# The last tile's second down product in two column halves, with its weights kept on chip

## The diff under test

The down product of the last tile is done for positions 0 to 255 and then for 256 to 511, each with all 22 x 8 blocks. The panels of that product are loaded once: 8 of the 11 go to the buffer of the attention values, which is free by then, 3 to the ring. The norm, scale and stores of the first half are placed among the products of the second half. The second half's last channel group is added to the sums by matmuls of its own.

```diff
+NTAIL = 8
+TH = T // 2
...
-    units = stage_ffn(3, 2)
+    units = stage_ffn(3, 2)[:2 * NJ]
     last = []
     for i, x in enumerate(units):
         last += [x] + ([("LF", 3, 1, (i - 3) // 2)] if 3 <= i < 19 and i % 2 else []) + ([("PL",)] if i == 2 * NJ - 1 else [])
     out += with_norm(last, 2, 2, 32, 2)
-    out += [("LM", 3, 2), ("LR", 3, 2)] + [(k, 3, 2, c) for c in range(8) for k in ("LX", "LF")]
-    return out
+    out += [("F", n, part, 0) for n in range(8) for part in range(2)]
+    front = {3: [("FM", 0)]}
+    for c in range(8):
+        front[4 + c] = [("FX", 0, c)]
+    for i, x in enumerate([("F", n, part, 1) for n in range(8) for part in range(2)]):
+        out += front.get(i, []) + [x]
+    return out + [("FM", 1)] + [("FX", 1, c) for c in range(8)]
...
+PANEL_SLOT = []
+RING_USE = []
+for _gi, _key in enumerate(PANEL_FEED):
+    if _key[0:2] == ("D2", 3) and _key[2] < NTAIL:
+        PANEL_SLOT.append(("tail", _key[2]))
+    else:
+        PANEL_SLOT.append(("slot", len(RING_USE) % NSLOT))
+        RING_USE.append(_gi)
+RING_NO = {gi: r for r, gi in enumerate(RING_USE)}
...
+        def panel_at(gi):
+            where, i = PANEL_SLOT[gi]
+            if where == "slot":
+                return ring[i][:]
+            return VV[:].rearrange("p a h b -> p (a h b)")[:, i * 2048:(i + 1) * 2048]
+        def cols(half):
+            return slice(TH * half, TH * half + TH)
...
-                    e.wait_ge(*at("slot%d" % (gi % NSLOT), gi))
+                    e.wait_ge(*at("%s%d" % PANEL_SLOT[gi], gi))
                     here["panel"] = gi
-                return gi, ring[gi % NSLOT], (blk % 16) * 128
-            def group(unit, b, rhs, first=None, opens=True, closes=True):
+                return gi, panel_at(gi), (blk % 16) * 128
...
-                    ins = e.matmul(pbk[b][:, :], lhsT=w[:, c0:c0 + 128], rhs=rhs(i), start=(opens and i == 0), stop=(closes and i == last),
+                    ins = e.matmul(pbk[b][:, 0:width], lhsT=w[:, c0:c0 + 128], rhs=rhs(i), start=(opens and i == 0), stop=(closes and i == last),
...
+            def final_down(n, part, half):
+                unit = ("F", n, part, half)
+                if part == 0:
+                    b, before = any_bank(unit, ("resid", "F", n, half))
+                    open_bank(before)
+                else:
+                    b = bank_of[unit] = bank_of["F", n, 0, half]
+                def first(k):
+                    if (n, half) == (0, 0) and part == 1 and k >= 8:
+                        e.wait_ge(*at("hid", 3, 2, 11 + k))
+                if (n, half) == (0, 0):
+                    e.wait_ge(*at("hid", 3, 2, 10 + 8 * part))
+                group(unit, b, lambda k: hF[:, 11 * part + k, cols(half)], first, part == 0, part == 1, TH)
+            def final_sums(half):
+                rest = [(late[:, cols(half)], ("acc", "F", half, 6 + (half == 0), 0)),
+                        (late[:, T:2 * T][:, cols(half)], ("acc", "F", half, 6 + (half == 0), 1))]
+                own = [(xfc(3, 2, 7)[:, cols(half)], ("resid", "F", 7, half)), (sq(7)[:, cols(half)], ("sq", "F", half, 7))]
+                for m in range(2):
+                    b, before = any_bank(("FM", half, m), ("xc", "F", half, 7) if m == 0 else ("lnd", "F", half))
+                    open_bank(before)
+                    e.wait_ge(*at(*rest[m][1]))
+                    ins = e.matmul(pbk[b][:, 0:TH], lhsT=onesf[:], rhs=rest[m][0], start=True, stop=(half == 0), skip_group_check=(half == 1))
+                    if half == 1:
+                        e.wait_ge(*at(*own[m][1]))
+                        ins = e.matmul(pbk[b][:, 0:TH], lhsT=onesf[:], rhs=own[m][0], start=False, stop=True, skip_group_check=True)
+                    ins.then_inc(*sig("mm", "FM", half, m))
...
+            def final_square(n, half):
+                e.wait_ge(*at("resid", "F", n, half))
+                wait_free(("tb", 2 + n % 2))
+                if (n, half) != (7, 1):
+                    free["tb", 2 + n % 2] = ("acc", "F", half, max(1, n), 1)
+                e.activation(out=sq(n)[:, cols(half)], in_=xfc(3, 2, n)[:, cols(half)], func=AF.Square).then_inc(*sig("sq", "F", half, n))
...
+            def final_resid(n, half):
+                a1 = late[:, cols(half)]
+                x = xfc(3, 2, n)[:, cols(half)]
+                e.wait_ge(*at("mm", "F", n, 1, half))
+                e.wait_ge(*at("xfn", 3, 1, n))
+                e.scalar_tensor_tensor(out=x, in0=pbk[bank_of["F", n, 1, half]][:, 0:TH], scalar=0.5 * C_FFN if tanh_form(3, 2, NJ - 1) else C_FFN,
+                                       in1=x, op0=ALU.mult, op1=ALU.add).then_inc(*sig("resid", "F", n, half))
+                if (n, half) != (7, 1) and n > 0:
+                    e.wait_ge(*at("resid", "F", n, half))
+                    if n == 1:
+                        e.tensor_tensor(out=a1, in0=xfc(3, 2, 0)[:, cols(half)], in1=x, op=ALU.add).then_inc(*sig("acc", "F", half, 1, 0))
+                    else:
+                        e.wait_ge(*at("acc", "F", half, n - 1, 0))
+                        e.tensor_tensor(out=a1, in0=a1, in1=x, op=ALU.add).then_inc(*sig("acc", "F", half, n, 0))
+                if n > 1:
+                    final_add_square(half, n - 1)
+                if (n, half) == (7, 0):
+                    final_add_square(half, 7)
+            def final_centre(half, c):
+                x = xfc(3, 2, c)[:, cols(half)]
+                e.tensor_tensor(out=x, in0=x, in1=pbk[bank_of["FM", half, 0]][:, 0:TH], op=ALU.subtract).then_inc(*sig("xc", "F", half, c))
+            def final_stats(half):
+                a1, a2 = late[:, cols(half)], late[:, T:2 * T][:, cols(half)]
+                e.wait_ge(*at("msq", "F", half))
+                if half == 1:
+                    final_centre(half, 0)
+                    final_centre(half, 1)
+                e.wait_ge(*at("mm", "FM", half, 1))
+                e.tensor_tensor(out=a2, in0=pbk[bank_of["FM", half, 1]][:, 0:TH], in1=a1, op=ALU.subtract).then_inc(*sig("lnd", "F", half))
+                for c in range(2 if half == 1 else 0, 4):
+                    final_centre(half, c)
+            def final_apply(half, c):
+                x = xfc(3, 2, c)[:, cols(half)]
+                if c > 3:
+                    final_centre(half, c)
+                e.wait_ge(*at("xc", "F", half, c))
+                if c == 0:
+                    e.wait_ge(*at("rstd", "F", half, 1))
+                e.tensor_tensor(out=x, in0=x, in1=late[:, T:2 * T][:, cols(half)], op=ALU.mult).then_inc(*sig("xhat", "F", half, c))
...
-                slot = gi % NSLOT
-                if gi >= NSLOT:
-                    e.wait_ge(*at(*panel_freed[gi - NSLOT]))
+                where, slot = PANEL_SLOT[gi]
+                if where == "tail":
+                    if slot == 0:
+                        e.wait_ge(*at("mm", "PV", 3, 7, 3))
+                elif RING_NO[gi] >= NSLOT:
+                    e.wait_ge(*at(*panel_freed[RING_USE[RING_NO[gi] - NSLOT]]))
                 n = (STAGE_PANEL0[stage] + p) * 128 * 2048
                 src = wpk[n:n + 128 * 2048].rearrange("(p f) -> p f", p=128)
-                e.dma_start(out=ring[slot][:], in_=src).then_inc(*landed("slot%d" % slot, gi))
+                e.dma_start(out=panel_at(gi), in_=src).then_inc(*landed("%s%d" % (where, slot), gi))
...
-            for t in (2, 3):
+            for c in range(8):
+                store_row(2, c)
+            for half in range(2):
+                s0 = 3 * T + TH * half
                 for c in range(8):
-                    store_row(t, c)
+                    e.wait_ge(*at("xfn", "F", half, c))
+                    e.dma_start(out=oTv[:, c, s0:s0 + TH], in_=xfc(3, 2, c)[:, cols(half)]).then_inc(*landed("st%d" % c, 3, half))
             for c in range(8):
-                e.wait_ge(*at("st%d" % c, NT - 1))
+                e.wait_ge(*at("st%d" % c, 3, 1))
```

More of the change, by code:

```diff
@@ L59, in blocks_of @@
         return "D%d" % w, range(n * 22 + 11 * part, n * 22 + 11 * part + 11)
+    if kind == "F":
+        _, n, part, half = unit
+        return "D2", range(n * 22 + 11 * part, n * 22 + 11 * part + 11)
     if kind in ("K", "Q", "W"):
@@ L77, in panel_key @@
     late = unit[0] == "D" and unit[1:3] == (2, 2) and unit[3] >= 8 - HELD
-    return stage, unit[1], blocks[i] // 16, late
+    return stage, 3 if unit[0] == "F" else unit[1], blocks[i] // 16, late
 def pack_weights(inp):
@@ L417 @@
            "halo_out", "tapa", "tap", "co", "sga", "gy", "mrg", "setup", "cons", "lntab", "xca", "xcd", "xfl", "vecl", "identl", "tril", "pastl"] + \
-          ["xbl%d" % t for t in range(1, NT)] + ["xq%d" % c for c in range(8)] + ["slot%d" % i for i in range(NSLOT)] + \
+          ["xbl%d" % t for t in range(1, NT)] + ["xq%d" % c for c in range(8)] + ["slot%d" % i for i in range(NSLOT)] + ["tail%d" % i for i in range(NTAIL)] + \
```

(46 more changed lines are left out.)

## What the kernel has to compute

```python
def layer_norm(x, g, b):
    mu = mean(x, axis=-1); var = mean(square(x - mu), axis=-1)
    return (x - mu) * rsqrt(var + LN_EPS) * g + b

def swiglu(x, w_up, w_down):                    # w_up 1024 x 5632, w_down 2816 x 1024
    gate, up = split(x @ w_up, 2)
    return (silu(gate) * up) @ w_down

x = layer_norm(ALPHA * x + 0.5 * swiglu(x, ffn1_w_up, ffn1_w_down), ln1_g, ln1_b)
mix = hybrid_mixer(x, ...)                      # block-sparse attention and a short gated convolution
x = layer_norm(ALPHA * x + mix, ln2_g, ln2_b)
x = layer_norm(ALPHA * x + 0.5 * swiglu(x, ffn2_w_up, ffn2_w_down), ln3_g, ln3_b)
```

## Where the time went without the edit

| what | before |
| --- | --- |
| median of 3 runs | 1835.07 us |
| fastest run | 1834.2 us |
| span of the profiled execution (slowest core) | 1835.4 us |
| spans of its 8 cores | 1827.3 to 1835.4 us |
| PE busy (matmuls) | 1747.2 us, 95% |
| DVE, ACT busy | 58%, 40% |
| chain that ended last | PE 84%, DVE 6%, issue 4%, ACT 3%, DMA 3% |
| queue of the weight panels (440 loads) | 234.45 MB, its packets took 80.3% of 16 engines' span |

### Its profile

One profiled execution on the slowest core, in us unless ns is written; L12 is line 12 of the kernel. 1 busy time (PEld: TensorE's weight loads), 2 busy tenths in 40 slices (PEclk: granted clock), 3 DMA queues, 4 the chain that ended last, 5 costly groups with the idle time before them and its releaser, 6 DMA issues.

```text
span 1835.4 us, 30672 instructions; the slowest of 8 cores (1827.3 to 1835.4 us)
## 1 busy us (share of the span) xinstructions
PE 1747.2 (95%) x9534; PEld 878.0 (48%) x9712; DVE 1058.3 (58%) x1977; ACT 730.8 (40%) x1571; POOL 239.6 (13%) x456
## 2 busy tenths in 40 slices
PE   6999999999999999999999988999989999899996
PEld 2444544444544444444645544544454555544442
DVE  1135456557555676556767677664666777626345
ACT  1114333344422332253444444435345665523332
POOL 2111111111111111111111110111110000011110
PEclk9999999999999999999999999999999999999998
DMA  9999998899889899999878967979974555589994
GB/s 161 168 169 158 189 174 139 155 200 164 133 137 151 137 172 185 161 199 167 136 121 142 149 110 136 180 131 201 167 119 79 84 93 92 109 147 151 153 171 99
DMA packets 85596, 270.08 MB, mean 147 GB/s; under 512 B 9408, under 2 KB 12480, under 8 KB 85440
## 3 DMA queue, kind: packets, MB, share of 16 engines
q0 software_dynamic: 67056, 234.45, 80.3%
q1 hardware_dynamic: 18384, 33.64, 5.9%
HBM read 485.70 MB, written 16.78 MB: 274 GB/s over the span
## 4 chain that ended last, share of the span: by engine, by line
PE 84%; DVE 6%; issue 4%; ACT 3%; DMA 3%; DVEq 0%; POOL 0%; ACTq 0%; POOLq 0%
PE scr L573 36%; PE pb L573 36%; DMA ring<-wpk 3%; PE pb L704 3%; PE scr L652 2%; PE pb L731 2%; PE scr L686 2%; PE pb L652 1%; ACT P L878 1%; DVE bm L1126 1%; PE scr L625 1%; PE pb L726 1%; PE scr L688 1%; ACT tb L822 0%; DVE tb L977 0%
## 5 line engine op out<-in xcount | busy, mean ns | idle before, releaser
L573 PE MATMUL pb<-xb,ring 128*128 128x512 bf16 x2429 | 569.5, 380 | 13.4 <-DVE tb L977 3.4
L573 PE MATMUL scr<-xb,ring 128*128 128x512 bf16 x2126 | 497.8, 382 | 29.1 <-POOL kmT L1279 13.5
L1265 POOL DMA_DIRECT2D ring<-wpk x440 | 233.8, 532 | 1539.8 <-PE scr L573 562.2
L573 PEld LDWEIGHTS pb<-xb,ring 128*128 128x128 bf16 x2496 | 237.6, 98 | 277.5 <-issue 16.1
L573 PEld LDWEIGHTS scr<-xb,ring 128*128 128x128 bf16 x2176 | 211.0, 98 | 275.6 <-issue 38.2
L573 PE MATMUL pb<-hF,ring 128*128 128x512 bf16 x779 | 178.1, 379 | 1.2
L573 PE MATMUL scr<-hF,ring 128*128 128x512 bf16 x779 | 177.1, 379 | 1.7 <-DVE hF L1208 0.9
L831 ACT ACTIVATE tb<-xf 128x512 f32<-128x512 f32 x80 | 50.5, 632 | 230.2 <-DVE xf L1015 196.5
L573 PEld LDWEIGHTS scr<-hF,ring 128*128 128x128 bf16 x796 | 76.7, 98 | 89.4 <-issue 2.9
L573 PEld LDWEIGHTS pb<-hF,ring 128*128 128x128 bf16 x804 | 77.1, 98 | 86.6
L878 ACT ACTIVATE P<-scr,bias 128x256 bf16<-128x256 f32 (+1 forms) x240 | 89.4, 481 | 72.2 <-DVE bias L1148 64.1
(11 more groups left out here) (145 smaller groups left out, 1841.3 us busy)
## 6 DMA issues: line engine op xcount, KB each, us to landing
ring<-wpk POOLq DMA_DIRECT2D x440, 512.0 KB, 9.9
spill<-xf SPq DMA_DIRECT2D x32, 256.0 KB, 15.9
xf<-xT SPq DMA_DIRECT2D x3, 2048.0 KB, 32.2
hF<-spill SPq DMA_DIRECT2D x24, 256.0 KB, 12.8
outT<-xf SPq DMA_DIRECT2D x24, 256.0 KB, 10.0
xb<-xT POOLq DMA_DIRECT2D x3, 1024.0 KB, 14.9
xf<-xT SPq DMA_DIRECT2D x8, 256.0 KB, 8.4
KT<-spill SPq DMA_DIRECT2D x8, 256.0 KB, 5.3
```

The source lines that it names most:

```text
L573: ins = e.matmul(pbk[b][:, :], lhsT=w[:, c0:c0 + 128], rhs=rhs(i), start=(opens and i == 0), stop=(closes and i == last), skip_group_check ...
L1265: e.dma_start(out=ring[slot][:], in_=src).then_inc(*landed("slot%d" % slot, gi))
```

## On the chip

The kernel needs nearly the same time, 0.26% more.

The changed kernel takes 1839.88 us, median of 8 runs (1838.71 to 1841.22), where the kernel before takes about 1835. The ratio is 1.0026 with a 95% interval of 1.0017 to 1.0036: it is slower by some 4.8 us, 0.26%. Some executions, half of the first eight of the kernel before among them, were slow (up to 18% longer, at a lower granted clock on one die), and the ratios leave them out.

What follows compares the result with a forecast made beforehand. TensorE, then a tail without it, was taken to bound the end. Alone, 1835.4 + 0.4 + 1.0 - 7 = 1829.8 us; with some 7 us of panel waits the end is about 1837. Predicted 1836.5 us, range 1829 to 1843.

Steps and rivals of the forecast that it cites:

- its mechanism: Last product's first half: panels of 16 blocks used up in 1.75 us each, 3.45 before; the weight queue cannot follow.
- Matmuls of 256 columns: Last product: 352 matmuls at 0.109 us each, 38.4 us against 38.0, a cost of 0.4 us.
- The tail: After the last product: half the columns, same number of steps; 12 us estimated, from 18.90.
- The extra sums of the first half: Two norm sums now standing between products: about 1.0 us, from 1.95 us for full width.
- The first failed step: Last panel's landing: hardly brought forward by freeing the issues, about 1803, where an unhindered first half wants it at 1796.
- The waits: First half of the last product: TensorE waits for panels 5 to 10, some 7 us, ending near 1805.
- the other failed step: Second half of the last product: put at 19.2 + 1.0 us after the first half ends near 1805.
- the prediction's terms: From the last product's start at 1778.50: first half to near 1805, second 19.2 + 1.0, tail 12; end about 1837.
- The gain at the tail: End of the kernel: about 7 us gained by the shorter tail, expected to be given back to panel waits.
- the strongest way to a slower kernel: Starved first half lets the granted clock fall; part of the second half runs at half speed, 1850 us.
- a queue that gets further ahead: Weight queue in the last product: if it gets further ahead than forecast, the kernel takes 1830 us.

## Afterwards

### Why the prediction was right in its mechanism and too small in two terms

The main cause: the first half uses each panel of weights for half as long, and the DMA engines, which also carry the output rows of tile 2 at that time, cannot bring the panels that fast. TensorE needs 8.9 us more to the first half's norm sums than without starvation (31.76 against 22.87 in the mean over the cores), and 7.6 of them are listed as waits for panels. That is more than everything that the change saves: with only five of the eleven panels loaded, and every instruction of the compute engines in place, the kernel took 1830.97 us, 0.9976 of before. Added up over the means: 8.9 us for late panels, 1.2 for a held accumulator bank, 0.9 for the extra sums and 0.4 for the narrower matmuls, less 6.8 saved at the tail, make the 4.6 us by which the end of the kernel got longer.

Point by point:

- Matmuls of 256 columns were put at 0.109 us, 0.4 us more for the product. Right: 209 of them, up to the norm sums of the first half, take 22.8 us when no panel is late, which is 0.109 us each.
- The tail was estimated at 12 us, from 18.90. Right: 12.0 us on the profiled core.
- The extra sums of the first half were put at 1.0 us. Nearly right: their records span 1.03 us, and the products behind them start 0.87 us later than they would.
- The first failed step is the landing of the last panel. The prediction said that an early issue would hardly bring it forward, since the DMA engines are already full, and put it at about 1803 for a product that starts at 1778.5, 24.5 us after the start. The mechanism was right and the size was not: in the kernel before, on the core that it was read from, that panel landed at 1805.1, and in the mean over the cores the early issue moved the landing from 26.4 to 26.3 us after the start, by nothing. An unhindered first half wants that panel after 17.5 us, so TensorE loses 26.3 - 17.5 = 8.8 us, which is the 8.9 measured, where some 7 had been forecast.
- The waits were forecast to begin with panel 5. They begin with panel 4 on three cores, the profiled one among them, with panel 5 on four and with panel 6 on one. The listed waits hold 7.6 of the 8.9 us. Most of the rest is the restart: a matmul's record ends 0.27 us after its start, where in a stream the next begins after 0.109, so each stop costs some 0.16 us beyond the idle time listed, and there are six on a core in the mean.
- The second half was put at 19.2 + 1.0 us, with no wait. This is the other failed step. The bank (the accumulator buffer) of the first half's mean is held until VectorE has subtracted it from the eighth channel group, and the seventh product of the second half wants that bank: TensorE stands still for 1.06 us. With a bank of its own for that mean, the stretch from the first half's sums to the second half's fell from 17.69 to 16.48 us on every core.

By the prediction's terms the stretch from the start of the last product is 26.5 + 20.2 + 12 = 58.7 us; it took 61.7 in the mean over the cores: 1.7 more in the first half, 1.1 in the second, the rest in the tail and rounding. The forecast of 1836.5 also lay about half a microsecond below that sum, which gives about 1837. So a loss of 4.8 us came out where 1.4 had been forecast. The gain at the tail was not just given back, it was exceeded: the kernel is slower by more than the uncertainty of its measurement. What was named as the strongest way to a slower kernel, a fall of the clock in the starved half, did not come: the clock was granted at 1.00 through the first half, although TensorE was busy only 3.08 of 5 us from 1795 to 1800.

What else the DMA engines carried decides whether the change pays. The prediction took the stores of tile 2 as given. With these stores started after the first half the panels landed 8 us sooner, the waits fell from 7.6 to 0.4 us in the mean over the cores and the kernel took 1831.98 us, 0.9981 [0.9971, 0.9990] of before. That is near the 1830 which the prediction named for a queue that gets further ahead. The kernel before was not run with later stores; its last product waited for no panel. The Trainium skill says on its page "DMA: Bandwidth & Descriptors", under "Queues, rings and completion order", that each DMA engine goes round-robin between the queue rows that have work for it, a packet at a time. The traces agree in that the queues share the engines, whichever load or store was issued first: the last loads of 512 KB, all issued by 1763.4 us and ahead of four of the eight stores, were still slowed by the stores, 40.3 us to landing (median of the last three) with them beside and 32.1 without. The step of a packet at a time no run here shows.

### What to carry to other kernels

Splitting a product so that it passes over its weights twice doubles the rate at which the first pass consumes them; put that rate against what the weight queue delivers (here a panel is used up in 1.75 us, and one landed every 3.6 us beside the stores) before counting what the shorter tail saves. More buffers and an earlier issue did not help here, where the DMA engines were already full: look for other traffic that can wait, such as stores that nobody reads, and move it into the pass that loads nothing. And follow each accumulator bank to its last reader when work of one half is laid beside products of the next.

### What the runs showed of the hardware that was not expected

Stores of 256 KB landed in 13.2 us (median of six) beside the weight loads and in 3.3 us (median of eight) without them. The core's DMA engines moved 190 to 201 GB/s from 1760 to 1785, with both at once, 174 from 1795 to 1800, with loads alone, and up to 403 with stores alone. The figures count bytes written; the loads turn float32 into bfloat16 on the way and read twice what they write. Moving the stores away gained the loads 8 us, although the stores' packets had filled the engines for only 12.9% of 48.2 us, or 6.2 us; why the gain is larger, no run tells. The panels of the last product landed 3.6 us apart (mean over the cores) beside the stores and 3.15 us apart without them.

Whether a load is slowed by loads issued after it stays open. Without the six behind it, no core waited more than 0.2 us for panel 4, for which the profiled core had waited 1.84 us; but that panel's landings on the eight cores overlap between the two kernels (3.9 to 7.2 us after the start of the product against 4.8 to 8.9).
